# Gate columns and a decode query by trips through memory, and a decode state with value features on partitions

## The chip, the cores and the metric

The kernel runs on the 8 cores of one Trainium2 chip, in one launch. The time is the device time of the slowest core, in microseconds (us); three runs of the kernel before gave 616.66, 617.12 and 617.53 us, so its median is 617.12 us. Engines are TensorE (PE in the rows, PEld for its weight loads), VectorE (DVE), ScalarE (ACT), GpSimd (POOL) and SyncE (SP), the last of which only issues DMAs here.

## The reference

One layer of a hybrid decoder on a prompt of 2048 tokens and on 8 decode samples, one per core: RMS norm, an input projection, then a gated short convolution beside an mLSTM with 4 heads of 128 features; an output projection; cross-attention to 256 memory rows; a SwiGLU block; a last norm. The part that the change touches is the mLSTM. For a chunk of tokens, with `b` the running sum of the log forget gates and `ig` the input gates:

```python
m_row = jnp.maximum(inter, jnp.max(dmat, axis=-1))            # running maxima
w = einsum('bhld,bhsd->bhls', q, k) * exp(dmat - m_row[..., None])
h = num / jnp.maximum(jnp.abs(den), jnp.exp(-m_row))[..., None]
# one step of a decode sample (chunk of one token):
C_new = decay * C + s * outer(v, k);  n_new = decay * n + s * k
num = C_new q;  den = n_new . q
```

The decode step is the same formula with one token: it reads a state `C` (4 x 128 x 128) and `n` (4 x 128) per sample, and returns the new ones.

## The kernel before

Each core owns 256 prompt tokens (two tiles of 128) and one decode token, which is column `DEC` = 256 of every tile of 258 columns. In a first stage (to about 190 us) a core runs over the blocks of tokens ahead of its own and builds the state; then the stage of this document begins. Weights come as a stream of pieces of 512 KB in an order fixed by hand (`UNITS`): SP loads piece `r` into one of four raw buffers when VectorE has finished with the piece four ahead, ScalarE makes its high half (L993), VectorE the low half (L1360), and TensorE multiplies (L574), three products for each pair. Every engine runs its own program in order; semaphores tie them.

The units come as gates, `q`, `k`, `v` (four heads each), then for each head `h`: `o`, `gc`, `hc`, `gb` and two tiles of memory keys `mk`. Between these units TensorE does the small products of the head: `head_scores` turns keys and values onto tokens and makes the scores; `head_mix` (behind `gb`) makes numerator and state update, for which it needs `weighed` and `vs_done` from VectorE (L1694 and L1699); `head_turn` (behind the second `mk`) turns the normalised `hn` back, for which ScalarE must have scaled it (L1210) with a factor that VectorE hands over at L1735.

Four quantities have to change their layout ahead of head 0. The input gates minus `b` and the maxima lie as rows on 4 partitions and are needed as columns: TensorE turns them with an identity (L763, L765). The three decode gates of each head, on 4 partitions in `dec_in`, are needed on all: VectorE spreads them over a diagonal (L1600) and TensorE multiplies with ones (L766). VectorE copies all of it to `cols` (L1610). The rows of maxima that all partitions need go to memory and back, with two DMAs that ScalarE issues (L1156, L1163). The decode value is spread over partitions by GpSimd: VectorE writes a diagonal (L1605), `partition_all_reduce` adds over it (L519). The decode state `c_dec` has key features on partitions. VectorE scales it, adds key times value (L1626, L1629, in `decode_state`), and TensorE multiplies it with the query and sums the normaliser with ones (L803, L804) between the products of head 0. SP loads the convolution state `st_conv` and `st_c` when the last `v` is done (L451, L452); VectorE waits for both before its loop over heads (L1679 and on), in whose first turn `decode_state` stands behind the low half of a weight and ahead of L1694, and `decode_sums` ahead of another low half.

Of the kernel before, what the change touches and what calls it, by code (L numbers as in the profile page):

```python
# [13 lines left out]
F32 = mybir.dt.float32  # L14
# [6 lines left out]
P = 128  # L21
# [6 lines left out]
HEADS = 4  # L28
# [111 lines left out]
def trunk(nc, x_pre, x_tok, x_own, mem_x, mem_tok, w_kv, w_st, wg_d, cst_d, mats_d, kvb_d, st_conv, st_c, st_n, st_m, kc_d, vc_d,  # L140
          y, o_fin, o_mk, o_mv):
    with ExitStack() as ctx:
# [10 lines left out]
        rows_d = nc.dram_tensor("rows_d", (1, HEADS * OWN), F32, kind="Internal").ap()  # L153
        cst = tensor(ctx, "cst", [P, NCST])
# [72 lines left out]
        with ExitStack() as three:  # L227
            qf = tensor(three, "qf", [P, HEADS, W])
            kf = tensor(three, "kf", [P, HEADS, W])
            vf = tensor(three, "vf", [P, HEADS, W])  # L230
            diag_v = tensor(three, "diag_v", [P, HEADS, P])
# [16 lines left out]
        def cut(n):  # L248
# [26 lines left out]
        dec_x_all = cut(3 * HEADS)  # L275
        dec_x = dec_x_all[0:HEADS, :]
        ks_dec = cut(HEADS)
        nq_dec = cut(HEADS)
# [25 lines left out]
        f_ready, ls_done, m0_copied, rows_done, dec_pre, dec_exp, dec_x_done = sems(  # L304
            "f_ready ls_done m0_copied rows_done dec_pre dec_exp dec_x_done")
        cols_done, cols_copied, diag_ready, vbc_done, dec_ready = sems("cols_done cols_copied diag_ready vbc_done dec_ready")
# [4 lines left out]
        em_set, hq_done, hs_done, dec_num, dec_abs, dec_h, dec_sq, dec_ss, dec_r = sems(  # L311
            "em_set hq_done hs_done dec_num dec_abs dec_h dec_sq dec_ss dec_r")
# [6 lines left out]
        padded, own_sq, own_added = sems("padded own_sq own_added")  # L319
# [56 lines left out]
        def _(sp):  # L376
# [66 lines left out]
            sp.dma_start(n_dec, st_n).then_inc(dec_loaded, 16)  # L443

            for r in range(2 * NR, NPIECE):
                piece(r)
                kind, m, _ = PIECE_OF[r]
                if (kind, m) == ("o", 1):

                    unit_done(sp, AT["v", HEADS - 1])  # L450
                    sp.dma_start(ub[:, :, WH - 2:WH], st_conv).then_inc(dec_loaded, 16)  # L451
                    sp.dma_start(c_dec, st_c).then_inc(dec_loaded, 16)  # L452
# [23 lines left out]
        def _(pool):  # L476
            st = Steps(pool, p_step)
            pool.memset(fin[:, F_PM:NFIN], 0.0).then_inc(fin_ready, 1)
            pool.memset(dec_x_all, 0.0).then_inc(padded, 1)
            pool.memset(rows[:, 0:OWN], 0.0).then_inc(padded, 1)  # L480
            pool.memset(mrows_all[:], 0.0).then_inc(padded, 1)
# [35 lines left out]
            pool.wait_ge(diag_ready, 1)  # L517
            pool.wait_ge(row_r, 2)
            pool.partition_all_reduce(sq[:], diag_v[:].rearrange("p h d -> p (h d)"), P, bass.bass_isa.ReduceOp.add).then_inc(vbc_done, 1)  # L519
# [51 lines left out]
        def _(pe):  # L571
# [187 lines left out]
            pe.wait_ge(rows_done, 1)  # L759
            pe.wait_ge(dec_x_done, 1)  # L760
            pe.wait_ge(row_r, 1)
            for i in range(TT):
                pe.matmul(b4[:, 4 * i:4 * i + 4], rows[:, i * P:(i + 1) * P], ident[:, 0:HEADS], start=True, stop=True)  # L763
            for i in range(TT):
                pe.matmul(b4[:, 20 + 4 * i:24 + 4 * i], mrows_all[:, OWN + i * P:OWN + (i + 1) * P], ident[:, 0:HEADS], start=True, stop=True)  # L765
            pe.matmul(b4[:, 8:20], ones, dec_x_all, start=True, stop=True).then_inc(cols_done, 1)  # L766

            pe.wait_ge(state_done, NPRE)

            def head_scores(h):  # L770

                if h == 0:
                    evacuated(pe, AT["v", HEADS - 1])
                    pe.wait_ge(row_r, 2)
                    pe.wait_ge(cols_copied, 1)
                else:
                    pe.wait_ge(new_state, h)
# [9 lines left out]
            def head_mix(h):  # L787
# [12 lines left out]
                if h == 0:  # L800
                    pe.wait_ge(dec_ready, 1)
                    for g in range(HEADS):
                        pe.matmul(b5[:, g:g + 1], c_dec[:, g, :], qf[:, g, DEC:DEC + 1], start=True, stop=True)  # L803
                    pe.matmul(b5[:, 4:8], ones, nq_dec, start=True, stop=True).then_inc(dec_num, 1)  # L804
# [163 lines left out]
        def _(act):  # L968
# [177 lines left out]
            for h in range(HEADS):  # L1146
# [5 lines left out]
                if h == 2:  # L1152

                    act.wait_ge(rows_done, 1)
                    act.wait_ge(xp_lo_done, KT * (NPRE + 1))
                    act.dma_start(rows_d[:].rearrange("o (h c) -> (o h) c", h=HEADS), mrows[:, 0:OWN]).then_inc(rows_out, 16)  # L1156
                    act.wait_ge(dec_pre, 1)
                    act.activation(dec_in, dec_in, ACT.Exp).then_inc(dec_exp, 1)
            for h in range(HEADS):
                take("v", h, vf[:, h, :], bias=col(C_BV + h))  # L1160
                if h == 0:
                    act.wait_ge(rows_out, 16)
                    act.dma_start(rows_b[:].rearrange("p h c -> p (h c)"), rows_d.to_broadcast([P, HEADS * OWN])).then_inc(rows_in, 16)  # L1163
            take("o", 0, mixed[:, HEADS, 0:DEC + 1], ACT.Exp, DEC + 1, scale=-1.0, bias=col(C_NBO))

            def head_exps(h):
# [9 lines left out]
                if h == 0:  # L1176
                    act.wait_ge(cols_copied, 1)
# [13 lines left out]
            def head_stats(h):  # L1191
# [4 lines left out]
                if h == 0:  # L1196
                    act.wait_ge(dec_num, 1)
                    act.activation(d_abs, b5[:, 4:8], ACT.Abs).then_inc(dec_abs, 1)
# [149 lines left out]
        def _(v):  # L1348
# [104 lines left out]
            v.wait_ge(padded, 3)  # L1453
# [118 lines left out]
            for t in range(TT):  # L1572
# [3 lines left out]
                else:  # L1576
# [6 lines left out]
            v.wait_ge(dec_loaded, 32)  # L1583
# [15 lines left out]
            v.wait_ge(dec_exp, 1)  # L1599
            v.tensor_tensor(dec_x.rearrange("p (h i) -> p h i", h=HEADS), ident[0:HEADS, 0:HEADS].rearrange("p (h o) -> p h o", o=1).to_broadcast([HEADS, HEADS, 3]),  # L1600
                            dec_in.rearrange("p (o i) -> p o i", o=1).to_broadcast([HEADS, HEADS, 3]), ALU.mult).then_inc(dec_x_done, 1)
            evacuated(v, AT["v", HEADS - 1])

            unit_done(v, AT["v", HEADS - 1])
            v.tensor_tensor(diag_v[:], ident.rearrange("p (o d) -> p o d", o=1).to_broadcast([P, HEADS, P]),  # L1605
                            vf[:, :, DEC:DEC + 1].to_broadcast([P, HEADS, P]), ALU.mult).then_inc(diag_ready, 1)
            st(v.memset(mixed[:, :, W - 1:W], 0.0))
            v.memset(v_tok[:, :, P:V1], 1.0).then_inc(set_up, 1)
            v.wait_ge(cols_done, 1)
            v.tensor_copy(cols, b4[:, 0:2 * TT * HEADS + 3 * HEADS]).then_inc(cols_copied, 1)  # L1610
            v.wait_ge(cols_copied, 1)
            v.wait_ge(dec_loaded, 64)

            st(v.tensor_tensor(ks_dec.rearrange("p (h o) -> p h o", o=1), kf[:, :, DEC:DEC + 1], dec_cols[:, :, 1:2], ALU.mult))
            st(v.tensor_tensor(n_dec.rearrange("p (h o) -> p h o", o=1), n_dec.rearrange("p (h o) -> p h o", o=1), dec_cols[:, :, 0:1], ALU.mult))
            st(v.tensor_tensor(c_dec, c_dec, dec_cols[:, :, 0:1].to_broadcast([P, HEADS, P]), ALU.mult))
            st.settle()
            st(v.tensor_tensor(n_dec, n_dec, ks_dec, ALU.add))
            st.settle()
            st(v.tensor_tensor(nq_dec.rearrange("p (h o) -> p h o", o=1), n_dec.rearrange("p (h o) -> p h o", o=1), qf[:, :, DEC:DEC + 1], ALU.mult))  # L1620
            v.wait_ge(set_up, 3)
            st.settle()

            def decode_state():
                v.wait_ge(vbc_done, 1)
                st(v.tensor_tensor(diag_v[:], sq[:].rearrange("p (h d) -> p h d", h=HEADS),  # L1626
                                   ks_dec.rearrange("p (h o) -> p h o", o=1).to_broadcast([P, HEADS, P]), ALU.mult))
                st.settle()
                v.tensor_tensor(c_dec, c_dec, diag_v[:], ALU.add).then_inc(dec_ready, 1)  # L1629
# [393 lines left out]
```

## Time and profile before

| what | value |
|---|---|
| median of three runs | 617.12 us |
| profiled execution, device time | 616.55 us |
| its span, slowest core (core 3) | 614.7 us |
| spans of the eight cores | 613.9 to 614.7 us |
| mean granted TensorE clock of the cores | 0.992 to 0.997 |
| TensorE busy | 603.1 us, 98% of the span |
| VectorE, ScalarE, GpSimd busy | 367.1, 282.2, 148.5 us |
| chain that ended last | TensorE 98% of the span |
| DMA | 97.88 MB, mean 159 GB/s |

The profile is of one execution. The busy share of an engine is an average over stages. The chain of work is followed back from the last instruction, at each step to what released it. A row of a timeline gives start, duration, engine, line, operation, and in brackets the idle time of the engine ahead of it with what ended that. Matmuls are pipelined, so a row's duration reaches into the next row; the distance between two starts is what a matmul costs.

### The profile page before, as it was taken

The numbers are of one execution on the slowest core, as the hardware profiler recorded it, in microseconds if no ns is written. First come the engines' busy times: TensorE is split into PE (matmuls) and PEld (weight loads), VectorE is DVE, ScalarE is ACT, GpSimd is POOL, SyncE is SP. The second block draws the span as 40 slices with busy tenths as digits, with TensorE's granted clock in tenths as the row PEclk, the third lists the DMA queues.
The fourth block names the chain that finished last, engine by engine and source line by source line (L and its number), as shares of the span: only waits on it lengthen the run. The fifth ranks groups of instructions, "written<-read, shape, count | busy, mean of one in ns | idle before, by whom it ended". The sixth has DMA issues, their size and how long they took to land.

```text
span 614.7 us, 11242 instructions; the slowest of 8 cores (613.9 to 614.7 us)
## 1 busy us (share of the span) xinstructions
PE 603.1 (98%) x4536; PEld 594.0 (97%) x4536; DVE 367.1 (60%) x698; ACT 282.2 (46%) x517; POOL 148.5 (24%) x140
## 2 busy tenths in 40 slices
PE   8999999999999999999999999999999999999994
PEld 7999999999999999999999977999999999999993
DVE  4755674553668048977687866586555555555541
ACT  4744252240645135655465554356455445453451
POOL 0000000100001020101269400283434434433330
PEclk9999999999999999999999999999999999999998
DMA  8996264531003205554696844295666666666632
GB/s 233 296 333 229 84 194 130 138 99 38 2 2 103 70 19 166 175 155 146 208 289 175 257 149 136 69 243 178 196 180 189 180 178 188 184 188 201 201 101 69
DMA packets 26948, 97.88 MB, mean 159 GB/s; under 512 B 3852, under 2 KB 4496, under 8 KB 25360
## 3 DMA queue, kind: packets, MB, share of 16 engines
q1 hardware_dynamic: 26312, 96.04, 52.3%
q10 hardware_dynamic: 584, 1.12, 0.7%
q8 instruction: 36, 0.59, 0.4%
q14 instruction: 16, 0.13, 0.1%
HBM read 93.45 MB, written 3.70 MB: 158 GB/s over the span
## 4 chain that ended last, share of the span: by engine, by line
PE 98%; DVE 0%; issue 0%; ACT 0%; DVEq 0%
PE gb L574 63%; PE gb L586 8%; PE gb L587 8%; PE gb L588 8%; PE side L608 2%; PE gb L637 1%; PE side L902 1%; PE side L574 1%; PE side L619 1%; PE side L637 1%; PE side L586 0%; PE side L587 0%; PE side L588 0%; DVE gained L1883 0%; PE side L806 0%
## 5 line engine op out<-in xcount | busy, mean ns | idle before, releaser
L993 ACT ACTIVATE w_hi<-w_raw 128x1024 fp32r<-128x1024 f32 x129 | 136.3, 1059 | 101.9 <-PE gb L574 97.3
L1360 DVE TENSOR_TENSOR w_lo<-w_raw,w_hi 128x1024 fp32r<-128x1024 f32 x128 | 167.0, 1311 | 12.3 <-ACT w_hi L993 11.9
L574 PE MATMUL gb<-xn_hi,w_hi 128*128 128x258 f32 (+1 forms) x584 | 165.9, 285 | 0.0
L574 PE MATMUL gb<-xn_lo,w_hi 128*128 128x258 f32 (+1 forms) x584 | 164.1, 281 | 0.0
L574 PE MATMUL gb<-xn_hi,w_lo 128*128 128x258 f32 (+1 forms) x576 | 163.6, 284 | 0.0
L574 PEld LDWEIGHTS gb<-xn_lo,w_hi 128*128 128x128 f32 x584 | 110.2, 189 | 0.1
L574 PEld LDWEIGHTS gb<-xn_hi,w_hi 128*128 128x128 f32 x584 | 109.8, 188 | 0.1
L574 PEld LDWEIGHTS gb<-xn_hi,w_lo 128*128 128x128 f32 x576 | 108.4, 188 | 0.0
L586 PE MATMUL gb<-wkv_hi,xp_hi 128*128 128x352 f32 (+1 forms) x300 | 97.1, 324 | 0.0
L587 PE MATMUL gb<-wkv_hi,xp_lo 128*128 128x352 f32 (+1 forms) x300 | 96.1, 320 | 0.0
L588 PE MATMUL gb<-wkv_lo,xp_hi 128*128 128x352 f32 (+1 forms) x300 | 95.5, 318 | 0.0
L1016 ACT ACTIVATE xp_hi<-x_raw,cst 128x256 fp32r<-128x256 f32 x64 | 29.4, 502 | 60.2 <-PE gb L588 58.0
L586 PEld LDWEIGHTS gb<-wkv_hi,xp_hi 128*128 128x128 f32 x300 | 56.4, 188 | 0.0
L587 PEld LDWEIGHTS gb<-wkv_hi,xp_lo 128*128 128x128 f32 x300 | 56.4, 188 | 0.0
L588 PEld LDWEIGHTS gb<-wkv_lo,xp_hi 128*128 128x128 f32 x300 | 56.4, 188 | 0.0
L564 POOL TENSOR_TENSOR hid<-gate,up 128x258 f32<-128x258 f32 x22 | 36.0, 1634 | 63.7 <-DVE up L1873 55.1
L574 PE MATMUL gb<-h_hi,w_hi 128*128 128x258 f32 x176 | 49.9, 284 | 0.0
L574 PE MATMUL gb<-h_hi,w_lo 128*128 128x258 f32 x176 | 49.7, 283 | 0.0
L574 PE MATMUL gb<-h_lo,w_hi 128*128 128x258 f32 x176 | 49.7, 283 | 0.0
L574 PE MATMUL gb<-act_hi,w_hi 128*128 128x258 f32 x128 | 36.6, 286 | 0.0
L574 PE MATMUL gb<-act_hi,w_lo 128*128 128x258 f32 x128 | 36.2, 283 | 0.0
L574 PE MATMUL gb<-act_lo,w_hi 128*128 128x258 f32 x128 | 36.2, 283 | 0.0
(298 smaller groups left out, 1071.4 us busy)
## 6 DMA issues: line engine op xcount, KB each, us to landing
w_raw<-w_st SPq DMA_DIRECT2D x129, 512.0 KB, 4.6
x_raw<-x_pre SPq DMA_DIRECT2D x13, 512.0 KB, 8.8
tok<-x_tok SPq DMA_DIRECT2D x6, 1024.0 KB, 13.4
w_raw<-w_kv SPq DMA_DIRECT2D x7, 512.0 KB, 7.7
x<-x_own SPq DMA_DIRECT2D x1, 1040.0 KB, 16.2
tok<-x_tok SPq DMA_DIRECT2D x2, 512.0 KB, 11.0
tok<-mem_tok SPq DMA_DIRECT2D x1, 1024.0 KB, 5.8
x_raw<-mem_x SPq DMA_DIRECT2D x2, 512.0 KB, 7.2
```

The source lines that it names most:

```text
L564: pool.tensor_tensor(hid[:, f % 2, :], gate[:, f % 2, :], up[:, f % 2, :], ALU.mult).then_inc(hid_done, 1)
L574: mm = pe.matmul(out, a, b, start=first and i == 0, stop=last and i == len(pairs) - 1)
L586: pe.matmul(bank[:, 0:c1 - c0], hi, wkv_hi[:, k, c0:c1], start=k == 0, stop=False)
L587: pe.matmul(bank[:, 0:c1 - c0], lo, wkv_hi[:, k, c0:c1], start=False, stop=False)
L588: mm = pe.matmul(bank[:, 0:c2 - c0], hi, wkv_lo[:, k, c0:c2], start=False, stop=k == KT - 1)
L608: mm = pe.matmul(st_banks[h // 2][:, h % 2 * V1:h % 2 * V1 + V1], kvp[:, b % 2, t, h * P:(h + 1) * P], sv[:, t, h, :], start=t == 0, stop= ...
L619: pe.matmul(b5[:, 0:P], state[:, 0, 0:P], state[:, 0, 0:P], start=True, stop=True)
L637: mm = pe.matmul(kv_bank(0, i)[:, 0:n], x_tile(0, k, t)[x_part], w[:, k, c0:c0 + n], start=k == 0 and step == 0, stop=False)
L902: mm = pe.matmul(bank[:, 0:OWN], mem_v[:, mt, k * P:(k + 1) * P], probt[:, h, mt, 0:OWN], start=mt == 0, stop=mt == MT - 1)
L993: act.activation(w_hi[:, r % NS, :], w_raw[:, i % NR, :], ACT.Copy).then_inc(w_hi_done, 1)
L1016: act.activation(xp_hi[:, slot_x(i), :], x_raw[:, j % XH, k % 4, :], ACT.Copy, scale=col(gain + k)).then_inc(xp_hi_done, 1)
L1360: v.tensor_tensor(w_lo[:, r % NS, :], w_raw[:, i % NR, :], w_hi[:, r % NS, :].bitcast(F32), ALU.subtract).then_inc(w_lo_done, 1)
```

## The change

The columns come through memory. When the rows of maxima are ready, SP (no longer ScalarE) writes them, and writes the input-gate rows and the second rows of maxima to `cols_d`; four DMAs read these back as columns of `cols`, element by element. The decode gates go to `gates_d` and back to all partitions. TensorE's turns, the diagonal of gates, the copy and GpSimd's sum over the value diagonal are gone, with three memsets at the start.

The decode query and key (column `DEC` of `qf` and `kf`) go to `kq_d`, element by element, and come back as rows on all partitions in `nkq`, beside the state's normaliser as a row. The state `st_c` is given and returned with value features on partitions, and is loaded before the weight stream goes on, ahead of the step that waits for `st_n`. VectorE scales it, adds value (a column) times key (a row) for each head when that head's `v` is there, and in `decode_state` multiplies state and normaliser with the query row and sums along the free axis; TensorE's products L803 and L804 and ScalarE's absolute value are gone. All of SP's new DMAs and waits stand behind the piece of `o` of head 1, ahead of the wait for the last `v` that was there.

```diff
                 if (kind, m) == ("o", 1):
+                    sp.wait_ge(rows_done, 1)
+                    sp.dma_start(rows_d..., mrows[:, 0:OWN]).then_inc(rows_out, 16)
+                    sp.dma_start(cols_d[0:1]..., ig_row[:, 0:OWN]).then_inc(cols_out, 16)
+                    sp.dma_start(cols_d[1:2]..., mrows[:, OWN:2 * OWN]).then_inc(cols_out, 16)
+                    evacuated(sp, AT["q", HEADS - 1])
+                    sp.dma_start(kq_d[:, C2:2 * C2]..., qf[:, :, DEC:DEC + 1]..., ...).then_inc(kq_out, 16)
+                    sp.wait_ge(outer_done, NPRE)
+                    sp.dma_start(nkq[:, 0]..., st_nr.to_broadcast([P, C2])).then_inc(kq_in, 16)
+                    sp.wait_ge(rows_out, 16)
+                    sp.wait_ge(xp_lo_done, KT * (NPRE + 1))
+                    sp.dma_start(rows_b..., rows_d.to_broadcast([P, HEADS * OWN])).then_inc(rows_in, 16)
+                    sp.wait_ge(cols_out, 32)
+                    for j in range(2):
+                        for i in range(TT):
+                            sp.dma_start(cols[...], cols_d[j:j + 1]...[i], ...).then_inc(cols_in, 16)
+                    sp.wait_ge(dec_exp, 1)
+                    sp.dma_start(gates_d..., dec_in).then_inc(gates_out, 16)
+                    evacuated(sp, AT["k", HEADS - 1])
+                    sp.dma_start(kq_d[:, 0:C2]..., kf[:, :, DEC:DEC + 1]..., ...).then_inc(kq_out, 16)
+                    sp.wait_ge(gates_out, 16)
+                    sp.dma_start(cols[...], gates_d.to_broadcast([P, 3 * HEADS])).then_inc(dgates_in, 16)
+                    sp.wait_ge(kq_out, 32)
+                    sp.dma_start(nkq[:, 1:3]..., kq_d.to_broadcast([P, 2 * C2])).then_inc(kq_in, 16)
                     unit_done(sp, AT["v", HEADS - 1])
                     sp.dma_start(ub[:, :, WH - 2:WH], st_conv).then_inc(dec_loaded, 16)
-                    sp.dma_start(c_dec, st_c).then_inc(dec_loaded, 16)
...
-            for i in range(TT):
-                pe.matmul(b4[:, 4 * i:4 * i + 4], rows[:, i * P:(i + 1) * P], ident[:, 0:HEADS], ...)
-            for i in range(TT):
-                pe.matmul(b4[:, 20 + 4 * i:24 + 4 * i], mrows_all[:, ...], ident[:, 0:HEADS], ...)
-            pe.matmul(b4[:, 8:20], ones, dec_x_all, start=True, stop=True).then_inc(cols_done, 1)
...
-                    for g in range(HEADS):
-                        pe.matmul(b5[:, g:g + 1], c_dec[:, g, :], qf[:, g, DEC:DEC + 1], ...)
-                    pe.matmul(b5[:, 4:8], ones, nq_dec, start=True, stop=True).then_inc(dec_num, 1)
...
+            def v_input(h):
+                evacuated(v, AT["v", h])
+                st(v.tensor_tensor(v_in[:, h:h + 1], vf[:, h, DEC:DEC + 1], dec_cols[:, h, 1:2], ALU.mult))
+                st.settle()
+                ins = v.scalar_tensor_tensor(out=c_dec[:, h, :], in0=nkq[:, 1, h, :], scalar=v_in[:, h:h + 1], in1=c_dec[:, h, :], op0=ALU.mult, op1=ALU.add)
...
             def decode_state():
-                v.wait_ge(vbc_done, 1)
-                st(v.tensor_tensor(diag_v[:], sq[:]..., ks_dec..., ALU.mult))
-                st.settle()
-                v.tensor_tensor(c_dec, c_dec, diag_v[:], ALU.add).then_inc(dec_ready, 1)
+                v.wait_ge(dec_ready, 1)
+                st(v.tensor_tensor(both, both, q_rows.to_broadcast([P, 2, C2]), ALU.mult))
+                st.settle()
+                st(v.tensor_reduce(nk_sum, nkq[:, 0:2], AX.X, ALU.add))
+                st.settle()
+                st(v.tensor_tensor(nkq[:, 0], c_dec, nkq[:, 2], ALU.mult))
+                st(v.tensor_tensor(nk_sum, nk_sum, dec_cols[:, :, 0:2]..., ALU.mult))
+                st.settle()
+                st(v.tensor_reduce(d_num, nkq[:, 0], AX.X, ALU.add))
+                st(v.tensor_tensor(d_rec, nk_sum[:, 0], nk_sum[:, 1], ALU.add))
+                st.settle()
+                st(v.scalar_tensor_tensor(out=d_abs, in0=d_rec, scalar=-1.0, in1=d_rec, op0=ALU.mult, op1=ALU.max))
+                st.settle()
```

`st` counts an instruction on a semaphore of VectorE, and `st.settle()` waits until all counted ones are done.

## Rows read from the trace of the kernel before

**Rows 1.** TensorE's waits on core 3: line waited for; total, times, longest.
```profile
PE gb L637 <- issue: 1.7, 1, 1.7
...
PE side L779 <- DVE small L1610: 0.4, 1, 0.4
```

**Rows 2.** Timeline of TensorE, core 3: start, duration, line, operation, idle before.
```profile
222.26 0.50 PE L763 MATMUL side<-mats,rows 128*128 128x4 f32 x4
...
223.81 0.41 PE L779 MATMUL side<-mats,kf 128*128 128x128 f32 x2 [0.37 <-DVE small L1610]
...
233.55 0.39 PE L795 MATMUL side<-fin,qg 128*128 128x129 f32 x2
...
234.67 0.95 PE L803 MATMUL side<-qf,fin 128*128 128x1 f32 x8
...
235.70 0.69 PE L806 MATMUL side<-vs_tok,k_tok 128*128 128x129 f32 x4
...
242.12 0.41 PE L815 MATMUL side<-mats,hn 128*128 128x128 f32 x2
```

**Rows 3.** Timeline of VectorE, core 3, head 0 and one row of head 1.
```profile
223.47 0.19 DVE L1610 COPY small<-side 128x28 f32<-128x28 f32 x1 [2.66 <-PE side L766]
224.67 0.17 DVE L1614 TENSOR_TENSOR small<-kf,small 128x4 f32<-128x4 f32 x1 [1.01 <-DMA fin<-st_c]
...
226.01 0.30 DVE L1679 TENSOR_SCALAR mixed<-mixed 128x257 f32<-128x257 f32 x1
...
229.43 0.68 DVE L1626 TENSOR_TENSOR diag_v<-sq,small 128x512 f32<-128x512 f32 x1
...
230.75 0.55 DVE L1694 TENSOR_TENSOR wmat<-side,emat 128x384 f32<-128x384 f32 x1
...
231.61 0.42 DVE L1699 TENSOR_TENSOR qg<-qf,g_bc 128x256 f32<-128x256 f32 x1
...
262.84 0.16 DVE L1648 TENSOR_TENSOR mixed<-mixed,small 128x1 f32<-128x1 f32 x1 [1.61 <-PE side L815]
```

**Rows 4.** Timeline of ScalarE, core 3: last key features, `o` taken, `hn` scaled.
```profile
208.01 0.48 ACT L1122 ACTIVATE kf<-gb,cst 128x258 f32<-128x258 f32 x1 [2.11 <-PE gb L574]
...
222.46 0.48 ACT L1122 ACTIVATE mixed<-gb,cst 128x257 f32<-128x257 f32 x1 [2.40 <-PE gb L574]
...
240.93 0.63 ACT L1210 ACTIVATE hn<-side,small 128x128 f32<-128x128 f32 x2 [0.49 <-DVE small L1735]
```

**Rows 5.** VectorE's groups by line and shape, core 3: count, busy us, mean ns.
```profile
L1769 DVE TENSOR_REDUCE small<-side 128x2 f32<-128x512 f32 x4 | 2.7, 686 | 3.6 <-PE side L574 3.6
...
L1679 DVE TENSOR_SCALAR mixed<-mixed 128x257 f32<-128x257 f32 x4 | 1.2, 295 | 2.7 <-ACT mixed L1122 2.6
```

**Rows 6.** Timeline of SP's DMA issues, core 3.
```profile
190.38 10.74 SPq L384 DMA_DIRECT2D w_raw<-w_st  x4
219.57 0.66 SPq L451 DMA_DIRECT2D ub<-st_conv  x1
```

**Rows 7.** DMA issues, core 3: KB each, us from issue to landing.
```profile
rows_b<-rows_d ACTq DMA_DIRECT2D x1, 512.0 KB, 4.6
```

**Rows 8.** TensorE's waits on core 7, as in the first group.
```profile
PE gb L637 <- issue: 1.0, 1, 1.0
PE gb L637 <- DVE wkv_hi L1462: 0.9, 1, 0.9
```

**Rows 9.** Stretches of core 7: us, TensorE busy (count), granted clock, DMA share, GB/s.
```profile
8.68:9.50 0.82, 0.82 (x5) 0.50 0.98 291
...
10.50:11.50 1.00, 1.00 (x5) 0.50 0.86 268
11.50:12.10 0.60, 0.60 (x3) 0.50 0.95 290
...
14.00:15.00 1.00, 1.00 (x9) 1.00 1.06 348
```

**Rows 10.** One stretch of core 3: busy (count) by engine, granted clock, DMA share, GB/s.
```profile
8.00:10.00 2.00, 2.00 (x9) 1.92 (x8) 1.50 (x2) 0.59 (x2) 0.00 (x0) 1.00 0.91 259
```

More of the change, by code:

```diff
@@ L137, in last_in_bank, with trunk @@
     return None
-def trunk(nc, x_pre, x_tok, x_own, mem_x, mem_tok, w_kv, w_st, wg_d, cst_d, mats_d, kvb_d, st_conv, st_c, st_n, st_m, kc_d, vc_d,
+def trunk(nc, x_pre, x_tok, x_own, mem_x, mem_tok, w_kv, w_st, wg_d, cst_d, mats_d, kvb_d, st_conv, st_c, st_n, st_nr, st_m, kc_d, vc_d,
           y, o_fin, o_mk, o_mv):
@@ L230, in trunk @@
             vf = tensor(three, "vf", [P, HEADS, W])
-            diag_v = tensor(three, "diag_v", [P, HEADS, P])
+            nkq = tensor(three, "nkq", [P, 3, HEADS, P])
         with ExitStack() as three:
@@ L443, in _ @@
             sp.dma_start(n_dec, st_n).then_inc(dec_loaded, 16)
+            sp.dma_start(c_dec, st_c).then_inc(dec_loaded, 16)
             for r in range(2 * NR, NPIECE):
@@ L1582, in _ @@
             v.wait_ge(m0_copied, 1)
[L1583 removed]
+            v.wait_ge(dec_loaded, 48)
             st(v.tensor_tensor(dec_t, f_row[:, DEC:DEC + 1], dec_m, ALU.add))
@@ new lines, in _ @@
+            v.wait_ge(dgates_in, 16)
+            v.wait_ge(dec_loaded, 48)
+            evacuated(v, AT["k", HEADS - 1])
+            st(v.tensor_tensor(c_dec, c_dec, dec_cols[:, :, 0:1].to_broadcast([P, HEADS, P]), ALU.mult))
+            st(v.tensor_tensor(ks_dec.rearrange("p (h o) -> p h o", o=1), kf[:, :, DEC:DEC + 1], dec_cols[:, :, 1:2], ALU.mult))
+            st(v.tensor_tensor(n_dec.rearrange("p (h o) -> p h o", o=1), n_dec.rearrange("p (h o) -> p h o", o=1), dec_cols[:, :, 0:1], ALU.mult))
@@ L1604, in _ @@
+            st.settle()
+            st(v.tensor_tensor(n_dec, n_dec, ks_dec, ALU.add))
+            v.wait_ge(kq_in, 32)
+            for h in range(HEADS):
+                v_input(h)
             unit_done(v, AT["v", HEADS - 1])
-            v.tensor_tensor(diag_v[:], ident.rearrange("p (o d) -> p o d", o=1).to_broadcast([P, HEADS, P]),
-                            vf[:, :, DEC:DEC + 1].to_broadcast([P, HEADS, P]), ALU.mult).then_inc(diag_ready, 1)
             st(v.memset(mixed[:, :, W - 1:W], 0.0))
@@ L1616, in _ @@
-            st(v.tensor_tensor(c_dec, c_dec, dec_cols[:, :, 0:1].to_broadcast([P, HEADS, P]), ALU.mult))
-            st.settle()
[L1618 to L1621, printed above, removed]
             st.settle()
             def decode_state():
-                v.wait_ge(vbc_done, 1)
-                st(v.tensor_tensor(diag_v[:], sq[:].rearrange("p (h d) -> p h d", h=HEADS),
-                                   ks_dec.rearrange("p (h o) -> p h o", o=1).to_broadcast([P, HEADS, P]), ALU.mult))
+                both = nkq[:, 0:2].rearrange("p j h d -> p j (h d)")
@@ L2018 @@
     s_conv = np.stack([a[:, F_SCONV:F_PM].reshape(P, HEADS, 2).transpose(2, 1, 0).reshape(2, C2) for a in fins])[None]
-    s_C = np.stack([a[:, F_C:F_N].reshape(P, HEADS, P).transpose(1, 2, 0) for a in fins])[None]
+    s_C = np.stack([a[:, F_C:F_N].reshape(P, HEADS, P).transpose(1, 0, 2) for a in fins])[None]
     s_n = np.stack([a[:, F_N:F_PCONV].T for a in fins])[None]
```

82 lines of the change are left out of this document (35 added, 47 removed).

## Prediction

> **What bounds the kernel now.** I read the chain of work that ended last, then the list of TensorE's waits, then the timelines of the four engines between 186 and 265 us, where all lines of the diff lie. The chain is TensorE for 98% of the span (the table of the profile). The list of its waits has four entries on core 3; the stage of the change has one, 0.4 us at L779, and a second one, 1.7 us at L637, is in the first 10 us [rows 1]. So what the change takes from TensorE is won in full, unless TensorE then arrives too early somewhere. That makes the second question the main one: who is next to last there? In the timeline of VectorE, head 0 runs from L1679 at 226.01, with one gap of 0.2 us, until it hands its factors to ScalarE, which scales `hn` until 240.93 + 0.63 = 241.56; TensorE turns `hn` (L815) at 242.12 [rows 2 to 4]. From the end of a VectorE instruction to the matmul that waited for it took 0.15 us (L1610 ends at 223.47 + 0.19 = 223.66, L779 starts at 223.81) [rows 2, 3]. TensorE therefore could not have turned `hn` before 241.71: VectorE's chain has 0.41 us of slack there and no more. In head 1 VectorE waits 1.61 us for L815, so behind head 0 TensorE sets the pace again and keeps what it has won or lost [rows 3].
>
> **TensorE's part.** The column transposes, the broadcast of the gates and the wait for their copy go: L779 can start where L763 starts, 223.81 - 222.26 = 1.55 us earlier. The decode products L803 and L804 go: 235.70 - 234.67 = 1.03 us [rows 2]. Sum 2.58 us. With all of it the time would be 617.12 - 2.58 = 614.54.
>
> **VectorE's part in head 0.** The scaling of `c_dec` and the normaliser move ahead, into the stretch in which VectorE waits for the value features (SP's wait for the last of them ends at 219.57 [rows 6]), and the copy of the columns goes; they cost nothing there. If that cover were gone, one instruction of 512 columns (0.68, as L1626) and four small ones of 0.2 would stand ahead of the loop, 1.5 us. The same cover takes the value updates of the first three heads. Behind the last value feature there is one small and one 128-wide instruction, done by about 220.7. The loop over heads can then start when ScalarE has taken `o` out, 222.46 + 0.48 = 222.94, say 222.97 with the hand-over, where it starts at 226.01 now: 3.04 us earlier [rows 3, 4]. Against that stands `decode_state`, which stays between the low half of a weight and the product L1694. Today it takes 230.75 - 229.43 = 1.32 us [rows 3]. The new one has five groups of dependent instructions:
> - a product of 1024 columns, twice the 512 of L1626. Two of those take the 1.32 us; less one fixed part (L1610, with 28 columns, takes 0.19) and with the hand-over that is some 1.25;
> - a sum of 1024 columns. The nearest row sums 512 columns out of PSUM in 0.69 us [rows 5]; doubled less one fixed part that is 1.2, with the hand-over 1.25;
> - a product of 512 (0.61 until the next may start) with a small one (0.2);
> - a sum of 512 (0.6) with a small one (0.2);
> - a small one (0.2).
>
> That is 4.3 us, 3.0 more than now. The earlier start and the longer state cancel: `hn` is ready at about 241.5 as before, on every core. So TensorE gains 0.4 us of its 2.58, say 0.45 (0.3 to 0.6 by the two sums), and waits for the rest: some 0.15 us at L795, which needs L1699 (231.61 + 0.42 = 232.03) and would be reached at 233.55 - 1.55 = 232.00, and close to 1.9 us at L815 [rows 2, 3]. `decode_sums` loses a wait on ScalarE and keeps its instructions.
>
> The unknown in this sum is the reduction from SBUF. A one-input instruction from SBUF, L1679, takes 0.295 us for 257 columns, where the reduction out of PSUM takes 0.69 for 512 [rows 5]. If the new sums ran at the rate of L1679 they would cost some 0.75 us less together, the gain would be 1.2 us and the wait at L815 some 1.2. The Trainium skill (VectorE: DVE Perf Modes, the perf-mode tier table) gives a reduction one element per cycle wherever its input lies, and the doubled rate only to copies and scalar instructions; by that the sum above stands, with the doubled rate it would be 615.9. Only a reduction out of PSUM is in the rows, which cannot tell the two apart.
>
> **The trips.** ScalarE's two DMAs and all the new ones go to SP's queue, behind the piece that SP finishes issuing at 190.38 + 10.74 = 201.12; its next wait now ends at 219.57, with the last value feature, and the next piece comes behind that. So what is queued behind SP's new waits, the weight pieces of head 1 above all, feels nothing for 18 us [rows 6]. SP's order is: rows and two columns out, the query out (each about 0.4 to 0.66 us to issue, the latter from the load of 512 small elements at 219.57), four column reads of 512 elements (2.6), by about 207; the key features are there at 208.01 + 0.48 = 208.5 [rows 4]; key out by 209.2; wait for it; rows in. With 4.6 us from issue to landing for each leg, which is what the 512 KB row broadcast took [rows 7], key and query stand on all partitions by about 218.8, and four value updates follow, some 0.55 each (below the 0.68 of 512 columns). That is in time up to 220.8.
>
> The last load ahead of the loop is then `st_conv` alone, as `st_c` is loaded early. Its issue begins at 219.57 and takes 0.66, as now [rows 6]; today VectorE goes on at 224.67, when `st_c`, queued behind it with 256 KB, has landed as well [rows 3]. So it lands between 220.3 and 224.67. With 4 KB it is nearer the lower end, and I take it as in time for 222.97; the upper end would cost 1.7 us.
>
> The Trainium skill (DMA: Bandwidth & Descriptors, Specifications) speaks against the trips: a transfer below 512 bytes is done as read, modify and write. None of the rows shows an element-wise store to memory. By that rule the time moves towards rival D.
>
> **What the wait does to the clock.** Here a loss comes in that is larger than the gain. In the first 10 us TensorE's waits were 1.0 and 0.9 us on core 7, and behind them the granted clock there is 0.50 (1.2 GHz, where it is 1.00 and 2.4 GHz otherwise) in every stretch from 8.68 to 12.10; core 3 waited 1.7 us and kept 1.00 [rows 1, 8, 9, 10]. The stall of some 1.9 us at L815 is as long as core 7's two waits together and longer than core 3's one, and it hits all eight cores, while the slowest of them is the time. At 0.50 core 7 started 5 matmuls in 1 us, at 1.00 it started 9 [rows 9]. A fall of the same length, 3.42 us, costs 3.42 x (1 - 5/9) = 1.52 us in a stage where TensorE is the bound.
>
> The Trainium skill (TensorE: Matmul & The Clock Gate, HAM oscillation) warns only of longer gaps than the one that I forecast; by that rule the clock stays up, and the time is that of rival B. The rows of core 7 speak against it.
>
> **Forecast (A).** 617.12 - 0.45 + 1.52 = 618.2. The profiled execution itself took 616.55, a span of 614.7 and 1.85 around it; on its scale the sum is 617.6. It lies 0.57 below the median of the runs, so I put the difference of +1.07 on the median. Own range 617.7 to 618.9: a core that is not the slowest may be the one that falls (the eight spans lie within 0.8), and a somewhat late `st_conv` adds a part of its 1.7.
>
> **Rivals.**
> - B, the clock holds: 617.12 - 0.45 = 616.7. For it speaks core 3, which stood still for 1.7 us and lost nothing; against it that the stall is as long as core 7's two waits and comes on eight cores, one of which is enough.
> - C, VectorE is not the bound: sums at the doubled rate, or a shorter state. The wait at L815 shrinks below what core 3 bore, the clock holds, and 1.2 us (615.9) up to all 2.58 (614.5) is won. Against it: every instruction ahead of L815 on VectorE is a row of today's timeline, and only the new ones are estimates.
> - D, slower, by the key's trip: SP waits for the store of 512 four-byte elements before it may issue rows in, and VectorE's value updates wait for those. It decides from a landing after 220.8 on, 2 us later than I reckon, and then each further microsecond delays the whole of head 0 and costs as much, with the fall of the clock on top. With both legs twice as long as the 4.6 us of the broadcast the landing is at 228, which delays by 7; with the store alone twice as long it is at 223.4, 2.6 us late: 617.12 - 0.45 + 2.6 + 1.5 = 620.8.
>
> That the change doesn't do what it says I leave out: the removed matmuls are named lines.
>
> **How the numbers follow.** A 0.47, B 0.27, C 0.11, D 0.15. A measurement of this kernel can tell about 0.2% (1.2 us) from no change: below 615.9 is faster, above 618.35 slower. C gives faster 0.11, with a little of B 0.12. A lies close under the upper bound; a third of it (0.15) and nearly all of D (0.13) are slower: 0.28. The rest, 0.60, is the same. The range leaves out most of C and of D: 615.9 (the doubled rate) to 619.2.
>
> **What would show it.** Each step has its line: L779's successor following `o`'s last matmul without a gap and no decode products in head 0 (the 2.58); the start of VectorE's loop at about 0.7 us behind the end of `o` (the trips and `st_conv` in time); the new sums at 1.2 and 0.6 us; the transposes of `hn` waiting near 1.9 us for ScalarE, with VectorE unbroken before it; and a granted clock of 0.50 on some cores for 3.4 us behind it, absent on others. A head 0 that starts late on VectorE, behind a DMA, would be D. No wait at the transposes of `hn` would be C and would make the forecast wrong; a wait with a clock of 1.00 on all cores would be B.

## The result, and the profile after

The changed kernel takes 644.23 us (median; 643.25 to 646.37) against 617.13 us of the kernel before beside it: 1.0445 times as long, 95% interval 1.043 to 1.046. The forecast was 618.2, with 619.2 as the upper end; the change costs 27.1 us and the prediction was wrong. In some executions of any kernel here one die of the chip shows a lower granted clock and the time is some per cent longer; ratios and intervals, and single times that stand without an interval, leave those executions out. The spans of the cores lie between 640.0 and 644.6 us. Three lines of the page of the slowest, core 5 (the span in 40 slices of 16 us: busy tenths of TensorE, its granted clock in tenths, GB/s of DMA):

```profile
PE   8999999999999911899999999999999999999994
PEclk8999999999999975899999999999999999999998
GB/s 251 290 342 186 99 261 54 78 148 2 2 35 119 30 1 51 125 158 165 151 208 289 154 241 139 122 149 212 195 193 176 188 176 184 190 177 216 203 100 67
```

TensorE's hole is in slices 15 and 16, 226 to 258 us; DMA moves 30 and 1 GB/s in slices 14 and 15. TensorE's waits on core 5 (line waited for: total, times, longest), which answer to [rows 1]:

```profile
PE gb L597 <- DVE w_lo L1359: 27.3, 1, 27.3
PE side L823 <- ACT hn L1209: 1.7, 1, 1.7
```

The second is the stall at the transposes of `hn` that I forecast as 1.9 us. The first is not in my sum: TensorE waits for the low half of the first weight of head 0, which VectorE makes behind the start of its loop. On the eight cores this wait is between 16.9 and 27.3 us; the two shortest, on cores 6 and 3, come behind another standstill of 5.0 and 3.6 us where TensorE turns the values of head 0 (L794). VectorE's timeline on core 5, against [rows 3]:

```profile
245.15 0.69 DVE L1612 TENSOR_TENSOR fin<-fin,small 128x512 f32<-128x512 f32 x1 [45.48 <-DMA small<-gates_d]
...
249.72 0.16 DVE L1601 TENSOR_TENSOR small<-vf,small 128x1 f32<-128x1 f32 x1 [3.55 <-DMA nkq<-kq_d]
...
251.87 0.30 DVE L1692 TENSOR_SCALAR mixed<-mixed 128x257 f32<-128x257 f32 x1 [0.20 <-DVE v_tok L1623]
...
255.29 1.22 DVE L1632 TENSOR_TENSOR nkq<-nkq 128x1024 f32<-128x1024 f32 x1
256.54 1.22 DVE L1634 TENSOR_REDUCE small<-nkq 128x8 f32<-128x1024 f32 x1
...
258.60 0.69 DVE L1639 TENSOR_REDUCE small<-nkq 128x4 f32<-128x512 f32 x1
...
259.59 0.56 DVE L1707 TENSOR_TENSOR wmat<-side,emat 128x384 f32<-128x384 f32 x1
```

The loop starts at 251.87, not near 223. It waited for the gates until 245.15 and for the key rows until 249.72. SP's issues on core 5, against [rows 6], then the time from issue to landing, against [rows 7]:

```profile
201.20 0.39 SPq L460 DMA_DIRECT2D kq_d<-qf  x1
...
206.18 0.33 SPq L465 DMA_DIRECT2D rows_b<-rows_d  x1
209.30 7.38 SPq L469 DMA_DIRECT2D small<-cols_d  x4
216.73 8.49 SPq L472 DMA_DIRECT2D gates_d<-small  x1
225.26 0.36 SPq L474 DMA_DIRECT2D kq_d<-kf  x1
227.60 0.33 SPq L476 DMA_DIRECT2D small<-gates_d  x1
244.95 0.33 SPq L478 DMA_DIRECT2D nkq<-kq_d  x1
```

```profile
rows_b<-rows_d SPq DMA_DIRECT2D x1, 512.0 KB, 19.3
...
kq_d<-kf SPq DMA_DIRECT2D x1, 2.0 KB, 19.7
small<-gates_d SPq DMA_DIRECT2D x1, 6.0 KB, 17.5
```

The row broadcast, 4.6 us before, takes 19.3. The key's store of 2 KB takes 19.7, and the gates' broadcast of 6 KB, issued behind it, 17.5. On the eight cores the row broadcast takes 12.8 to 23.2 us and the gates' broadcast 9.7 to 17.5, and from the issue of the key's store to key and query rows on all partitions it is 21.1 to 24.5 us. Stretches of core 5 (us; busy and count of TensorE, its weight loads, VectorE, ScalarE, GpSimd; granted clock; DMA share; GB/s):

```profile
206.00:224.00 18.00, 18.00 (x151) 17.95 (x150) 0.00 (x0) 3.81 (x7) 0.00 (x0) 1.00 0.90 24
...
236.00:244.00 8.00, 0.00 (x0) 0.00 (x0) 0.00 (x0) 0.00 (x0) 0.00 (x0) 0.50 0.00 0
...
255.50:260.20 4.70, 4.68 (x22) 4.70 (x23) 4.53 (x9) 2.42 (x4) 0.00 (x0) 0.50 0.33 112
271.00:273.00 2.00, 2.00 (x11) 2.00 (x11) 0.96 (x5) 1.10 (x3) 0.00 (x0) 0.50 0.78 270
```

Behind the query's store the DMA engines are 90% busy at 24 GB/s; behind the key's, nothing moves at all although the gates' broadcast is under way. After the long wait TensorE's clock is 0.50 until 260.2, and again behind the stall at `hn`. The sum on core 5: 27.3 + 1.7 - 2.58 (the matmuls and the wait taken out), plus 4.7 x (1 - 5/9) = 2.1 for the first stretch at half clock and 1.4 for the second (what such a fall cost in the first run below) gives 29.9; its span is 644.6 - 614.7 = 29.9 us longer.

### The profile page after: what moved, and what is told of

It reads as the page before. It is cut to its first block, busy times and chain, and to the rows that moved or that the text cites. A ratio compares the mean times of both kernels' runs of the same rounds, so it can differ in the third digit from the quotient of the medians.

```text
span 644.6 us, 11216 instructions; the slowest of 8 cores (640.0 to 644.6 us)
## 1 busy us (share of the span) xinstructions
PE 603.5 (94%) x4516; PEld 594.0 (92%) x4516; DVE 370.0 (57%) x707; ACT 280.8 (44%) x516; POOL 145.2 (23%) x136
## 4 chain that ended last, share of the span: by engine, by line
PE 57%; DVE 2%; issue 0%; ACT 0%; DVEq 0%
PE gb L597 52%; PE side L910 1%; PE side L597 1%; DVE w_lo L1359 0%; DVE gained L1896 0%; PE side L890 0%; PE side L881 0%; PE side L823 0%; PE side L814 0%; PE side L809 0%; PE side L808 0%; PE side L797 0%; PE side L922 0%; DVE yc L1729 0%; PE side L637 0%
## 5 line engine op out<-in xcount | busy, mean ns | idle before, releaser
L597 PE MATMUL gb<-xn_hi,w_hi 128*128 128x258 f32 (+1 forms) x584 | 167.7, 288 | 27.3 <-DVE w_lo L1359 27.3
L1359 DVE TENSOR_TENSOR w_lo<-w_raw,w_hi 128x1024 fp32r<-128x1024 f32 x128 | 166.3, 1305 | 12.0 <-ACT w_hi L1001 11.6
L597 PEld LDWEIGHTS gb<-xn_hi,w_hi 128*128 128x128 f32 x584 | 111.6, 191 | 27.6 <-issue 27.5
L597 PEld LDWEIGHTS gb<-xn_lo,w_hi 128*128 128x128 f32 x584 | 111.9, 192 | 0.1
L597 PEld LDWEIGHTS gb<-xn_hi,w_lo 128*128 128x128 f32 x576 | 110.0, 191 | 0.0
L546 POOL TENSOR_TENSOR act_lo<-mixed,act_hi 128x258 fp32r<-128x258 f32 x8 | 8.8, 1098 | 129.9 <-ACT act_hi L1191 129.9
## 6 DMA issues: line engine op xcount, KB each, us to landing
tok<-x_tok SPq DMA_DIRECT2D x2, 512.0 KB, 11.6
```

The lines of the kernel that those rows point to most:

```text
L546: pool.tensor_tensor(act_lo[:, k, :], mixed[:, k, :], act_hi[:, k, :].bitcast(F32), ALU.subtract).then_inc(act_lo_done, 1)
L597: mm = pe.matmul(out, a, b, start=first and i == 0, stop=last and i == len(pairs) - 1)
L1359: v.tensor_tensor(w_lo[:, r % NS, :], w_raw[:, i % NR, :], w_hi[:, r % NS, :].bitcast(F32), ALU.subtract).then_inc(w_lo_done, 1)
```

## The experiments

Two theories stood against each other. S: the stores of the query and the key, 512 elements of four bytes each, hold up the memory. R: the four column reads of 512 elements each, ahead in SP's queue, back it up.

**Both stores in runs.**

```diff
-  sp.dma_start(kq_d[...].rearrange("o (h p) -> (o p) h", h=HEADS), qf[:, :, DEC:DEC + 1]...)
+  sp.dma_start(kq_d[...].rearrange("o (h p) -> (o h) p", h=HEADS), mrows[:, 0:P])
...
-  sp.dma_start(kq_d[...].rearrange("o (h p) -> (o p) h", h=HEADS), kf[:, :, DEC:DEC + 1]...)
+  sp.dma_start(kq_d[...].rearrange("o (h p) -> (o h) p", h=HEADS), mrows[:, 0:P])
```

> The two stores of the decode query and key as 512 four-byte elements are replaced by stores of the same bytes to the same places in 4 runs of 512 bytes, from the rows of maxima; the decode query and key rows are therefore not the right numbers. All waits, issues and read-backs stay. Theory S (the element-wise stores hold up the memory): the loop over heads on VectorE starts near 223, TensorE's 27.3 us at gb are gone, and the time is that of my forecast, 616.7 to 618.2, with the 1.7 us at the transposes of hn still there. Rival R (the four element-wise reads of the columns back up SP's queue): they are all still there, so the time stays above 635.

617.27 us against 616.65, ratio 1.0014 (1.0004 to 1.0024). S holds and R falls: the four column reads are all still there. VectorE and ScalarE on core 4, the slowest:

```profile
219.21 0.16 DVE L1601 TENSOR_TENSOR small<-vf,small 128x1 f32<-128x1 f32 x1 [0.35 <-DMA nkq<-kq_d]
...
223.91 0.30 DVE L1692 TENSOR_SCALAR mixed<-mixed 128x257 f32<-128x257 f32 x1 [2.41 <-ACT mixed L1130]
...
227.33 1.22 DVE L1632 TENSOR_TENSOR nkq<-nkq 128x1024 f32<-128x1024 f32 x1
...
231.63 0.56 DVE L1707 TENSOR_TENSOR wmat<-side,emat 128x384 f32<-128x384 f32 x1
```

```profile
223.30 0.48 ACT L1130 ACTIVATE mixed<-gb,cst 128x257 f32<-128x257 f32 x1 [2.40 <-PE gb L597]
```

SP's issues of the key's store (here in runs) and of the read that waits for it, on core 4, then the landings of the two broadcasts:

```profile
213.87 0.29 SPq L474 DMA_DIRECT2D kq_d<-mrows  x1
...
215.30 0.43 SPq L478 DMA_DIRECT2D nkq<-kq_d  x1
```

```profile
rows_b<-rows_d SPq DMA_DIRECT2D x1, 512.0 KB, 9.2
...
small<-gates_d SPq DMA_DIRECT2D x1, 6.0 KB, 2.9
```

From VectorE's loop on this is my forecast: the loop starts 0.13 us behind the end of ScalarE's `o`, and the state takes 231.63 - 227.33 = 4.30 us. The rows are in place at 219.2, the latest of the eight cores (213.5 to 219.2), where I forecast 218.8; that the two lie so close is luck. The key's store goes out at 213.87, not by 209.2, as the column reads and the gates' store hold SP until then, and the two legs behind it take 5.3 us together, not 9.2. The row broadcast takes 9.2 us here, and 4.8 to 9.2 on the eight cores, so only the part of the 19.3 above some 9 is the stores' doing; the gates' broadcast takes 2.5 to 3.7. The stall at `hn` is 1.7 us on all eight cores. Here the clock can be read alone. The transposes of `hn` on core 4, then on core 5 (min/median/max ns, then first and last start, in heads 0 and 1):

```profile
L823 PE MATMUL side<-mats,hn x4: 270/272/327, 242.5 to 264.3; 128*128 128x128 f32 x4
...
L823 PE MATMUL side<-mats,hn x4: 270/272/328, 241.5 to 261.9; 128*128 128x128 f32 x4
```

The 3 us behind the stall, core 4, then core 5 (columns as above):

```profile
243.00:246.00 3.00, 3.00 (x17) 3.00 (x16) 2.36 (x7) 0.74 (x3) 0.00 (x0) 0.51 0.74 221
...
242.00:245.00 3.00, 3.00 (x28) 3.00 (x26) 2.36 (x7) 0.89 (x4) 0.00 (x0) 1.00 0.81 253
```

Core 4 fell to half clock behind the stall, core 5 did not, after the same wait. From head 0 to head 1 core 4 needs 21.8 us and core 5 20.4: the fall costs 1.4. It came on cores 2, 3 and 4, whose spans are 615.0 to 615.4, the three longest.

**One store at a time.** Each run undoes one half of the edit above.

> Only the query's store goes in 4 runs; the key's stays element by element (the query row is not the right numbers). Theory S: the key's store is issued near 209 and takes 10 to 17 us to land, rows on all partitions come 4.7 us later, VectorE's loop starts near 231 to 236 where 223 would do: 8 to 13 us over the time of the kernel with both in runs, 626 to 631. Rival R: as the changed kernel, about 640.

628.84 us (two executions), ratio 1.0198 (1.0179 to 1.0218), 11.6 above the run with both in runs and within my 626 to 631.

> Only the key's store goes in 4 runs; the query's stays element by element (the key row is not the right numbers). Theory S: reads of the memory crawl until about 222 as in the changed kernel, columns come at 226, the gates and the rows at about 233, VectorE's loop starts near 236: 10 to 14 us over the kernel with both in runs, 628 to 632. Rival R: about 640. If the prices of the two stores add up, this run and the one with the key's store alone together are 27 us above twice the kernel with both in runs.

626.50 us (two executions), ratio 1.0160 (1.0141 to 1.0180), 9.2 above it; my 628 to 632 is missed by 1.5. Together 20.8, where both stores at once cost 644.23 - 617.13 less the 0.62 of the runs, 26.5. They don't add up. When the key's store alone is element by element it goes out while TensorE still has the values to do, so a part of its time costs nothing; behind the query's store it goes out later, and that part is lost. SP's issues and then one stretch of core 0, key alone element by element:

```profile
210.54 0.89 SPq L474 DMA_DIRECT2D kq_d<-kf  x1
211.58 0.40 SPq L476 DMA_DIRECT2D small<-gates_d  x1
228.43 0.33 SPq L478 DMA_DIRECT2D nkq<-kq_d  x1
```

```profile
214.00:228.00 14.00, 14.00 (x117) 13.95 (x116) 0.00 (x0) 2.49 (x5) 0.00 (x0) 1.00 0.01 0
```

The store goes out at 210.54 where it was 225.26 behind the query's; the issue that waits for it comes 17.9 us later, and for 14 us nothing moves, although the gates' broadcast is under way all that time (17.0 us).

**The columns in runs of 16 bytes, the stores as they were.**

```diff
-  cols_d[j:j + 1].rearrange("o (h i p) -> i (o p) h", h=HEADS, i=TT)[i], ...
+  cols_d[j:j + 1, C2 * i:C2 * (i + 1)].rearrange("o (p x) -> (o p) x", x=HEADS)
```

> Both element-wise stores stay; the four column reads of 512 four-byte elements each become reads of 128 runs of 16 bytes (the columns are not the right numbers). Theory S: the reads were only victims, so the time stays within 4 us of 644. Rival R: the queue is free, and the time falls to 616.7 to 620.

640.29 us, ratio 1.0384 (1.0364 to 1.0404): the reads are worth some 4 us in the jam, and are not its cause.

**A store by itself, on the kernel before.**

```diff
                 if (kind, m) == ("o", 1):
+                    evacuated(sp, AT["k", HEADS - 1])
+                    sp.dma_start(kq_d.rearrange("o (h p) -> (o p) h", h=HEADS), kf[:, :, DEC:DEC + 1]...)
                     unit_done(sp, AT["v", HEADS - 1])
```

> The kernel before with one addition: SP stores the key column in 512 four-byte elements when the key is there (near 209), ahead of its wait for the last v; nothing reads it, and SP waits for it only far behind. Blocking (the store holds up other reads of the core as well): the row broadcast and the loads of st_conv and st_c, which are issued while it runs or just behind it, land 3 to 12 us later than before, VectorE's step that waited for st_c until 224.67 comes at 227 or later, and the time is 618.5 to 622. Slow for itself only: these landings stay as before, and so does the time, 616.7 to 617.5.

Two executions took 621.17 and 621.47 us against a median of 616.71 before, within my 618.5 to 622; there is no interval for them. Core 6: one stretch, and VectorE's step that waits for `st_c`; then the same stretch and step of the kernel before:

```profile
214.00:220.00 6.00, 6.00 (x52) 6.00 (x51) 0.34 (x1) 0.95 (x2) 0.00 (x0) 1.00 1.33 29
```

```profile
228.52 0.17 DVE L1619 TENSOR_TENSOR small<-kf,small 128x4 f32<-128x4 f32 x1 [3.27 <-DMA fin<-st_c]
```

```profile
214.00:220.00 6.00, 6.00 (x52) 6.00 (x52) 0.29 (x1) 0.96 (x2) 0.00 (x0) 1.00 0.02 4
```

```profile
223.90 0.17 DVE L1614 TENSOR_TENSOR small<-kf,small 128x4 f32<-128x4 f32 x1 [0.62 <-DMA fin<-st_c]
```

Nobody reads what the store writes. The row broadcast is issued at 210.48 (210.52 in the kernel before, where it has landed by 215.0); here 29 GB/s still move in 214 to 220, some 170 KB, far more than the 2 KB of the store. VectorE's step that waits for `st_c` comes 4.6 us later. The store holds up the reads of others.

**What about the store is dear.** The same two stores go to places some distance apart, and the rows that are read back are stored in runs, as above.

```diff
+  kq_s = nc.dram_tensor("kq_s", (2 * C2, P), F32, kind="Internal").ap()
...
+  sp.dma_start(kq_s[0:C2, 0:1].rearrange("(h p) o -> p (h o)", h=HEADS), kf[:, :, DEC:DEC + 1]...)
```

> Both element-wise stores of 512 elements go to places 512 bytes apart, which nothing reads, and SP waits for them where it did; the rows that are read back are stored in 4 runs as in the first run (not the right numbers). By elements (each piece has its price wherever it goes): about as the changed kernel, 640 or more. By neighbours (pieces that fall into the same 512 bytes hold up one another): the landing falls to a few us and the time to 617 to 622.

> As before with the elements 64 bytes apart, 8 in 512 bytes. Proportional to the neighbours in 512 bytes: 2 to 5 us from issue to issue as at 512 bytes, and 617 to 618.5. If what matters is that two elements share 512 bytes at all: 6 us or more, and 620 or more.

> As the run with elements 512 bytes apart, but 8 bytes apart: 64 elements share 512 bytes instead of 128 (densely stored) or 1. From the issue of the key's store to the next issue that waits for it there were 6 to 18 us when dense and 2 to 5 us at 512 bytes. Proportional to the neighbours in 512 bytes: about half the dense value, 4 to 9 us, and the time 618 to 623. Only touching elements hold each other up (any gap ends it): 2 to 5 us, 617 to 618.5. Neighbours do not matter and the gain had another cause: 6 to 18 us, 635 or more.

| distance of elements | in 512 bytes | time, us | ratio to before | key's store to the issue that waits for it, eight cores, us |
|---|---|---|---|---|
| 4 bytes (the change) | 128 | 644.23 | 1.0445 (1.043 to 1.046) | 10.6 to 19.7 |
| 8 bytes | 64 | 627.02 and 627.34 | 1.0166 (1.012 to 1.021) | 4.3 to 7.9 |
| 64 bytes | 8 | 617.47 | 1.0015 (1.0003 to 1.0026) | 1.9 to 3.4 |
| 512 bytes | 1 | 618.25 | 1.0012 (1.0001 to 1.0022) | 1.8 to 4.5 |

SP on core 2 at 512 bytes: the key's store, and the issue that waits for it (the last) 4.5 us later; on core 5 at 8 bytes it is 7.8 us:

```profile
211.19 2.43 SPq L477 DMA_DIRECT2D kq_s<-kf  x1
...
215.69 0.33 SPq L481 DMA_DIRECT2D nkq<-kq_d  x1
```

```profile
216.58 0.38 SPq L477 DMA_DIRECT2D kq_s<-kf  x1
...
224.41 0.33 SPq L481 DMA_DIRECT2D nkq<-kq_d  x1
```

Number, size and source of the elements are the same in all four rows, and the price falls with their distance until at 64 bytes it is gone; the last three rows bear two more stores, in runs. At 8 bytes the waits came as I expected from half the neighbours (4 to 9 us), but the time lies above my 618 to 623. That touching elements alone are dear is ruled out by the same row. Two readings are left open: that the price goes with how many elements share a small piece of memory, and then whether that piece is 512 bytes or less, as nothing between 8 and 64 bytes was run; or that it goes with the whole stretch that a store covers (2, 4, 32 and 256 KB here).

**VectorE's state.** On the run with both stores in runs, the product and sum of normaliser and key rows move ahead of the loop.

```diff
-            def decode_state():
+            def decode_norms():
...
                 st(v.tensor_reduce(nk_sum, nkq[:, 0:2], AX.X, ALU.add))
                 st.settle()
+
+            decode_norms()
+
+            def decode_state():
                 st(v.tensor_tensor(nkq[:, 0], c_dec, nkq[:, 2], ALU.mult))
```

> The stores of query and key stay in 4 runs each, as in the first run (those rows are not the right numbers); the product of normaliser and key rows with the query and its sum, 1.22 us each, move from decode_state in head 0 to the place ahead of VectorE's loop, where VectorE waits 2.4 us for ScalarE. Theory V (VectorE's longer state is what keeps TensorE from its 2.58 us): the 1.7 us at the transposes of hn go, no clock falls there, and the time is 616.65 - 2.58 = 614.1, up to 614.8. Rival (something else is late at the same place, ScalarE or the maxima): the wait stays above 1 us and the time stays at 616.5 or more.

615.93 us, ratio 0.9979 (0.9970 to 0.9988), and 0.9 to 1.0 us of the stall left on every core: between the two theories. I had placed the pair behind the wait for `st_conv`, and core 2 shows what that costs:

```profile
223.14 1.23 DVE L1632 TENSOR_TENSOR nkq<-nkq 128x1024 f32<-128x1024 f32 x1 [1.32 <-DMA ub<-st_conv]
...
225.65 0.30 DVE L1696 TENSOR_SCALAR mixed<-mixed 128x257 f32<-128x257 f32 x1
```

**Query and key in 16-byte pieces.** VectorE copies the four columns side by side, one store has 128 pieces, and the rows lie feature-major; then the same with the moved pair.

```diff
-  sp.dma_start(kq_d[:, 0:C2].rearrange("o (h p) -> (o p) h", h=HEADS), kf[:, :, DEC:DEC + 1]...)
+  sp.dma_start(kq_d[:, 0:C2].rearrange("o (p h) -> (o p) h", h=HEADS), kq_flat[:, HEADS:2 * HEADS])
```

> The right query and key, but first copied by VectorE to a dense tile of 4 columns per partition and stored as 128 pieces of 16 bytes each instead of 512 of 4; the rows lie feature-major, and VectorE reads them with a step of 4. Theory S by pieces (a store is slow in proportion to its pieces): a landing of 14 to 17 us becomes 3.5 to 4.3, the rows are in time, 617 to 618.5. Theory S by length (any store in short pieces is as slow, whatever their number): still 14 us or so, 635 or more. With strided reads slower than dense ones, decode_state is longer and the wait at hn over 2 us, up to 619.5.

> The dense stores of 16-byte pieces and the moved normaliser together, with all numbers right. By the theory of pieces and theory V: no long wait, nothing at the transposes of hn, 614.1 to 615.5, faster than the kernel before by 0.2 to 0.4%. If stores of 16 bytes are as slow as of 4: 635 or more.

The first took 618.99 and 619.56 us in two executions (no interval), the second 619.70, ratio 1.0044 (1.0032 to 1.0057). Fewer and longer pieces, 128 of 16 bytes for 512 of 4, end the jam (number and length were not tried apart), but my 614.1 to 615.5 for the second is missed. Core 2 of the second:

```profile
221.93 0.16 DVE L1610 TENSOR_TENSOR small<-vf,small 128x1 f32<-128x1 f32 x1 [3.21 <-DMA nkq<-kq_d]
...
225.71 1.97 DVE L1643 TENSOR_REDUCE small<-nkq 128x8 f32<-128x1024 f32 x1
...
231.13 1.13 DVE L1649 TENSOR_TENSOR nkq<-fin,nkq 128x512 f32<-128x512 f32 x1
```

With a step of 4 the sum of 1024 takes 1.97 us where it took 1.22, and the product of 512 takes 1.13 where it took 0.69; the rows come 4.3 us later than on the same core with both stores in runs (217.68).

**Turned first, stored in runs.** TensorE turns the columns to rows, and the pair stands ahead of the wait for `st_conv`.

```diff
+                if u == AT["v", 0]:
+                    evacuated(pe, AT["k", HEADS - 1])
+                    for j, f in enumerate((kf, qf)):
+                        mm = pe.transpose(b4[0:HEADS, j * P:(j + 1) * P], f[:, :, DEC:DEC + 1]..., ident)
...
+            v.tensor_copy(t_row[:, 0:2 * P], b4[0:HEADS, 0:2 * P]).then_inc(kq_rows, 1)
...
+                    sp.dma_start(kq_d.rearrange("o (j h p) -> (o h) j p", j=2, h=HEADS), t_row[:, 0:2 * P]...)
```

> All numbers right: TensorE turns the query and key columns to 4 rows of 128 each behind the unit of v of head 0 (two matmuls, some 0.22 us), VectorE copies them, and one store takes them out in 8 runs of 512 bytes; the normaliser products stand ahead of VectorE's wait for st_conv (in the run with the moved normaliser they stood behind it and began at 223.14 instead of 221.82). Theory S with V: rows in time, VectorE's loop starts some 0.3 us after ScalarE has taken o out, decode_state is 2.45 us shorter, nothing waits at hn, and TensorE keeps 2.58 - 0.22 = 2.36 us: 614.5 to 615.3, faster than the kernel before. If something else is late at hn, a wait of 0.5 us or more stays there and the time is 615.5 to 616.5.

614.96 us against 616.71, ratio 0.9970 (0.9960 to 0.9979): it beats both kernels, and lies within my 614.5 to 615.3, though not on every core by the way that I gave. Six cores wait 0.2 us or nothing at `hn`. Core 4, the slowest, still waits 1.7, as does core 5. VectorE has the rows of core 4 at 221.16, the latest of all (core 0, which waits for nothing there, at 218.35), and starts its loop at 225.82 (core 0 at 223.40), with nothing but the value updates and the moved pair in between; VectorE's rows and TensorE's wait:

```profile
221.16 0.16 DVE L1608 TENSOR_TENSOR small<-vf,small 128x1 f32<-128x1 f32 x1 [3.51 <-DMA nkq<-kq_d]
...
225.82 0.30 DVE L1703 TENSOR_SCALAR mixed<-mixed 128x257 f32<-128x257 f32 x1 [0.23 <-DVE small L1637]
```

```profile
PE side L828 <- ACT hn L1214: 1.7, 1, 1.7
```

An earlier trip of the query and key rows was not tried.

## Why the prediction was wrong, point by point

- **TensorE's 2.58 us**: held. From ScalarE's last key features to the transposes of `hn` it is 242.12 - 208.01 = 34.11 us in the kernel before, and 239.49 - 207.80 = 31.69 us with the query and key turned, on core 0, where TensorE waits for nothing: 2.42 us less, where 2.58 less an estimated 0.22 for the turn is 2.36. With both stores in runs it is 33.64 (core 5), 0.47 less, where I forecast that 0.45 is left behind the stall.
- **VectorE's loop and state**: held with the stores in runs. The loop starts behind `o` when the rows are there, and `decode_state` takes 4.30 us for a forecast 4.3, its sums 1.22 and 0.69. The Trainium skill (VectorE: DVE Perf Modes, the perf-mode tier table) gave a reduction one element per cycle wherever its input lies. The trace agrees: 512 columns take 0.69 us from SBUF, as out of PSUM [rows 5].
- **The stall at `hn`**: 1.7 us for a forecast 1.9, on all eight cores.
- **The clock**: held. It fell behind this stall on 3 of 8 cores in the run with both stores in runs and cost 1.4 us (forecast 1.52); in the changed kernel it fell there again, as the stretch of core 5 shows. The Trainium skill (TensorE: Matmul & The Clock Gate, HAM oscillation) warns of longer gaps; here the clock fell behind 1.7 us on some cores, and the measurement decides. With the stores in runs the measured change is +0.62 us (0.25 to 1.48 by the interval) for a forecast of +1.07.
- **The trips**: failed. The step is "With 4.6 us from issue to landing for each leg, ... key and query stand on all partitions by about 218.8". I priced the store of 512 four-byte elements by a broadcast read, whose pieces are long. Measured is 19.7 us for the key's store on core 5, and 21.1 to 24.5 us for both legs on the eight cores where I had 9.2. Rival D named the place and a late landing, but let each leg be twice as long at most (9.2 us, a landing at 228) and gave the store no effect on anyone else; VectorE has the rows at 245.7 to 249.9. The other half of the trips was priced worse still: the query's store, for which my sum had no price at all since nobody waits for it early, held up the row broadcast (19.3 us; 9.2 at most with both stores in runs), the columns behind it, and through SP's queue the key's store, which goes out at 224.1 to 226.5 on the eight cores (207.4 to 213.9 with both in runs). SP's order was too tight even without that: I had the key out by 209.2. No row of the kernel before bounded such a store from above, so the upper end of the range rested on a guess that I had called a rival's price.
- The Trainium skill (DMA: Bandwidth & Descriptors, Specifications), which has transfers below 512 bytes done as read, modify and write, pointed the right way. By the runs shortness alone is not the price: the same 1024 short writes, 64 or 512 bytes apart, left the time within 0.2% of before.

## What to carry to other kernels

A column of an SBUF tile should not be stored to memory element by element into a dense row: turn it on chip first (two matmuls here) and store it in runs. Leaving 64 bytes between the elements made the store cheap as well, but what it costs to read such a row back was not tried. Where a change adds a kind of DMA that the trace doesn't show, its upper bound is open, and all that stands behind it in the queue and all reads under way belong to its price. An engine freed of work gains only up to the next late hand-over, and a wait of 1.7 us there cost another 1.4 in clock on three cores of eight.

## What the runs showed that I had not expected

- Dense element-wise stores hold up reads that have nothing to do with them: 0 GB/s for 14 us, a 6 KB broadcast that takes 17.5 us where it takes 2.5 to 3.7 beside stores in runs. By what mechanism they do so these runs don't show.
- The distance of the elements decides: 627.34 us at 8 bytes, 617.47 at 64.
- A step of 4 makes VectorE's sum 1.97 us for 1.22. The Trainium skill (Vector Engine (DVE) Microarchitecture Reference, Measured stream behaviour on trn2) has the full rate only where consecutive elements come in adjacent pairs; the rows agree.
- After equal stalls of 1.7 us three cores lost the full clock and five kept it.
